# Reordering the start of a fused encoder layer on eight cores: when the third input tile, the diagonal blocks and the output weights are loaded or built

**Profiler page.** The page is one execution under the profiler, slowest core; times in us unless marked ns, Lnnn a source line. Parts: engine busy times, 40 slices in busy tenths (PEclk is TensorE's granted clock), DMA queues, the critical chain, the costliest instruction groups (busy, mean ns, idle before and its releaser), DMA issues.

```text
span 1207.8 us, 28755 instructions; the slowest of 8 cores (1198.8 to 1207.8 us)
## 1 busy us (share of the span) xinstructions
PE 1144.2 (95%) x9548; PEld 550.7 (46%) x9548; DVE 853.7 (71%) x1610; ACT 689.7 (57%) x1029; POOL 276.2 (23%) x410
## 2 busy tenths in 40 slices
PE   2799999999999999999999999999999999999985
PEld 0444444444444444444444444444444444444442
DVE  4534767858576785867678586777858677785877
ACT  3435565756466575646657564565756556574654
POOL 4101121312112131221213122121222212122225
PEclk9999999999999999999999999999999999999998
DMA  9983325224343523435352343525234352522424
GB/s 212 206 150 89 91 89 159 107 104 113 123 127 116 159 99 123 106 126 127 114 163 102 118 110 123 127 106 165 85 126 109 125 140 106 158 58 88 117 81 175
DMA packets 61488, 148.61 MB, mean 123 GB/s; under 512 B 7456, under 2 KB 40480, under 8 KB 59168
## 3 DMA queue, kind: packets, MB, share of 16 engines
q1 hardware_dynamic: 58752, 138.75, 37.8%
q0 software_dynamic: 2016, 7.87, 4.0%
q10 hardware_dynamic: 576, 0.15, 0.1%
HBM read 85.66 MB, written 33.55 MB: 99 GB/s over the span
## 4 chain that ended last, share of the span: by engine, by line
PE 77%; DVE 9%; issue 6%; DMA 4%; ACT 2%; POOL 1%; DVEq 0%; ACTq 0%; SPq 0%; POOLq 0%
PE ps L432 17%; PE ps L443 15%; PE ps L589 15%; PE ps L544 9%; PE ps L494 8%; PE ps L513 4%; PE ps L524 3%; DMA sb_Wp<-w_in 2%; PE ps L485 2%; DMA sb_XT<-xT 2%; DVE sb_XTOK L968 1%; PE ps L533 1%; PE ps L556 1%; ACT sb_PT L693 1%; DVE sb_PT L860 1%
## 5 line engine op out<-in xcount | busy, mean ns | idle before, releaser
L432 PE MATMUL ps<-sb_XN,sb_Wp 128*128 128x512 bf16 x1152 | 269.1, 379 | 1.4
L443 PE MATMUL ps<-sb_XN,sb_Wp 128*128 128x512 bf16 (+1 forms) x1024 | 232.5, 376 | 2.7 <-ACT sb_TH L677 2.1
L693 ACT ACTIVATE sb_PT<-ps 128x1024 bf16<-128x1024 f32 x188 | 191.6, 1022 | 71.8 <-PE ps L513 71.5
L432 PEld LDWEIGHTS ps<-sb_XN,sb_Wp 128*128 128x128 bf16 x1152 | 106.2, 98 | 133.9 <-issue 20.6
L860 DVE TENSOR_TENSOR sb_PT<-sb_PT,sb_ET 128x1024 bf16<-128x1024 bf16 x192 | 139.6, 754 | 29.3 <-ACT sb_PT L693 29.2
L1037 POOL TENSOR_TENSOR sb_MA<-sb_TO,sb_SGA 128x256 bf16<-128x256 f32 x128 | 90.3, 706 | 301.5 <-DVE sb_TO L874 295.2
L743 ACT ACTIVATE sb_TH<-sb_XTOK 128x1024 bf16<-128x1024 f32 x60 | 63.3, 1055 | 163.0 <-DVE sb_XTOK L968 129.0
L443 PEld LDWEIGHTS ps<-sb_XN,sb_Wp 128*128 128x128 bf16 x1024 | 95.8, 98 | 113.6 <-issue 12.6
L975 DVE SCALAR_TENSOR_TENSOR sb_XTOK<-sb_XTOK,sb_SS,sb_fgb 128x1024 f32<-128x1024 f32 x60 | 90.7, 1512 | 77.0 <-POOL sb_SS L1046 77.0
L589 PE MATMUL ps<-sb_Wo,sb_MTC 128*128 128x512 bf16 x512 | 131.1, 379 | 0.0
L589 PE MATMUL ps<-sb_Wo,sb_MTA 128*128 128x512 bf16 x496 | 127.5, 379 | 0.8 <-ACT sb_PT L693 0.5
(11 more groups left out here) (101 smaller groups left out, 1446.1 us busy)
## 6 DMA issues: line engine op xcount, KB each, us to landing
sb_R<-sb_HB SPq DMA_DIRECT2D x256, 135.0 KB, 3.3
sb_XT<-xT SPq DMA_DIRECT2D x15, 2048.0 KB, 8.5
sb_XTOK<-xtok SPq DMA_DIRECT2D x60, 512.0 KB, 3.4
y<-sb_XTOK SPq DMA_DIRECT2D x60, 512.0 KB, 2.7
sb_Wp<-w_in POOLq DMA_DIRECT2D x9, 512.0 KB, 28.0
sb_XT<-xT SPq DMA_DIRECT2D x4, 512.0 KB, 8.0
sb_R<-xT SPq DMA_DIRECT2D x1, 2048.0 KB, 17.6
sb_Wo<-w_out POOLq DMA_DIRECT2D x4, 512.0 KB, 24.5
```

The lines of the kernel that those rows point to most:

```text
L432: m = t.matmul(P, lhsT=weight(kc, c0, 128), rhs=xn_of(stage[1], kc, x0, 512), start=(kc == 0), stop=(kc == KC - 1))
L443: m = t.matmul(out, lhsT=weight(kc, c0, 128), rhs=x, start=(kc == 0), stop=(kc == KC - 1))
L693: a.activation(out=PT[:, i % 2, kb, :, :], in_=PSA[:, b:b + 2, :], func=AF.Exp, scale=0.125, bias=kbias[:, kcol:kcol + 1] if edge else 0.0 ...
```

**Starting point.**

- three timed runs: 1208.66, 1234.72, 1276.88 us (median 1234.72)
- the profiled execution: 1209.44 us, span 1207.8 us
- cores in it: 1198.8 to 1207.8 us, granted clock 0.993 to 0.995
- TensorE busy: 1144.2 us, 95%
- VectorE, ScalarE, GpSimd busy: 853.7 us (71%), 689.7 us (57%), 276.2 us (23%)
- TensorE busy in the first 13.2 us, the next 33.0 us, the next 40.8 us: 1.21, 14.57, 40.8 us
- DMA engines' busy share in the same three stretches: 0.85, 1.01, 1.03 and 0.98

**Task.**

```python
h = rms_norm(x, norm_g)                       # over the 1024 channels
proj = h @ w_in                               # 1024 x 2816
q, k, v, g_attn, u_conv, g_conv = jnp.split(proj, SPLITS, axis=-1)
# 8 query heads, 2 key/value heads of 64; |t-s| <= 128, ALiBi penalty, a sink logit per head
attn = windowed_gqa(q, k, v, sink)
# GLU -> depthwise convolution, width 31 -> LayerNorm over 512 channels -> swish
conv = conformer_conv(u_conv, dw_w, dw_b, ln_g, ln_b)
mix = jnp.concatenate([attn * jax.nn.silu(g_attn), conv * jax.nn.silu(g_conv)], axis=-1)
y = rms_norm(x + mix @ w_out, final_g)
```

**Change tried.** On SyncE the norm constants `ng` are loaded first. Unit 0 comes in two loads of 1 MB and not four of 512 KB, and slice 0 of the input weights is issued behind the first, slice 1 behind the second. Unit 2 is not issued before slice 4 has landed, and the stages that work on it stand later in the lists of TensorE, ScalarE and VectorE. GpSimd builds the diagonal blocks only once VectorE has found the root of unit 1, and issues the output weights only once the sixteen copies of `R` of the first window have landed.

```diff
@@ -59,22 +59,22 @@
 PE_FIRST = (
     "ss0@4 ss1 ss2 ss3",
     "rb@3 ss0@4 ss1 ss2 ss3 k@0 v@1 rb+1@6 gl0@2 gv0@5 gl1@7 gv1@0 gl2@1 gv2@2 gl3@5 gv3@3",
-    "k@7 v@0 gl0@1 gv0@2 gl1@5 gv1@3 ss0@4 ss1 gl2@7 gv2@0 ss2 ss3 gl3@1 gv3@2 q0@5 q1@3 q2@6 q3@7 "
-    "ga0@0 ga1@1 ga2@2 ga3@5 gc0@0 gc1@1 gc2@2 gc3@3")
+    "k@7 v@0 gl0@1 gv0@2 gl1@5 gv1@3 gl2@7 gv2@0 gl3@1 gv3@2 q0@5 q1@3 q2@6 q3@7 "
+    "ss0@4 ss1 ga0@0 ss2 ss3 ga1@1 ga2@2 ga3@5 gc0@0 gc1@1 gc2@2 gc3@3")
 ACT_FIRST = (
     "sq0 sq1 sq2 sq3",
     "sq0 sq1 sq2 sq3 ke ve gt0 gt1 gt2 gt3",
-    "sq0 sq1 ke ve et sink gt0 gt1 sq2 sq3 gt2 gt3 qe0 qe1 qe2 qe3 gat0 gat1 gat2 gat3 gct0 gct1 gct2 gct3")
+    "ke ve et sink gt0 gt1 gt2 gt3 sq0 sq1 qe0 qe1 qe2 qe3 sq2 sq3 gat0 gat1 gat2 gat3 gct0 gct1 gct2 gct3")
 DVE_FIRST = (
     "va vb vc vd",
     "xn0 xn1 xn2 xn3 va vb vc vd xs+1 xn0+1 xn1+1 xn2+1 xn3+1 gu0 gu1 gu2 gu3",
-    "et gu0 gu1 gu2 half gu3 va vb vc vd gad0 gad1 gad2 gad3 gcd0 gcd1 gcd2 gcd3")
+    "et gu0 gu1 gu2 half gu3 gad0 va vb gad1 vc vd gad2 gad3 gcd0 gcd1 gcd2 gcd3")
 POOL_FIRST = (
     "w0 w1 w2 w3 w4 w5 w6 w7 w8 w9 dg0 dg1 dg2 dg3 w10 w11 w12 w13",
     "",
     "")
 SP_FIRST = (
-    "ldt ldt+1 c",
+    "ng ldt ldt+1 c",
     "",
     "ldt R")
 
@@ -307,7 +307,7 @@
 
 
         s_const = {n: sem("c_" + n) for n in ("ng", "dww", "cvec", "kb", "id", "id32", "sink", "fg")}
-        s_w, s_x0 = [sem("w%d" % i) for i in range(14)], [sem("x0_%d" % i) for i in range(4)]
+        s_w, s_x0 = [sem("w%d" % i) for i in range(14)], [sem("x0_%d" % i) for i in range(2)]
         s_memset, s_iota, s_dg = sem("memset"), sem("iota"), sem("dg")
         s_identb, s_half, s_df = sem("identb"), sem("half"), sem("df")
         s_dabs, s_mask, s_esink = sem("dabs"), sem("mask"), sem("esink")
@@ -369,15 +369,20 @@
                                         ("sink", esink[:], sink_d.to_broadcast([128, 8])),
                                         ("fg", fgb[:], fg_d.to_broadcast([128, D]))):
                         h.dma_start(out=dst, in_=src).then_inc(s_const[n], 16)
+                elif kind == "ng":
+                    h.dma_start(out=ng[:], in_=ng_d).then_inc(s_const["ng"], 16)
                 elif kind == "ldt":
                     if x == 0:
-                        for p in range(4):
-                            h.dma_start(out=XT[:, 2 * p:2 * p + 2, :].rearrange("p k c -> p (k c)"),
-                                        in_=xT_d[0, :, 1024 * p:1024 * p + 1024]).then_inc(s_x0[p], 16)
+                        for p in range(2):
+                            h.dma_start(out=XT[:, 4 * p:4 * p + 4, :].rearrange("p k c -> p (k c)"),
+                                        in_=xT_d[0, :, 2048 * p:2048 * p + 2048]).then_inc(s_x0[p], 16)
                     else:
                         if x >= 2:
 
                             released(h, ("rb", 0 if x == 2 else x - 1, ()))
+                        if x == 2:
+
+                            h.wait_ge(s_w[4], 16)
                         h.dma_start(out=x_of(x)[:, :, :].rearrange("p k c -> p (k c)"),
                                     in_=xT_d[x, :, :]).then_inc(s_xr if x == 1 else s_xt, 16)
                 elif kind == "R":
@@ -606,7 +611,7 @@
                         released(a, ({"gt": "gv", "gat": "ga", "gct": "gc"}[kind], x, ix))
                 return TH[:, n % 3, :]
 
-            for n, dst, src in (("id", identf, ident_d), ("id32", id32, id32_d), ("ng", ng[:], ng_d),
+            for n, dst, src in (("id", identf, ident_d), ("id32", id32, id32_d),
                                 ("dww", dww, dww_d.rearrange("p a b -> p (a b)"))):
                 a.dma_start(out=dst, in_=src).then_inc(s_const[n], 16)
             for kind, x, ix, _ in act_walk:
@@ -633,7 +638,7 @@
                 elif kind == "sq":
                     p = ix[0]
                     if x == 0:
-                        a.wait_ge(s_x0[p], 16)
+                        a.wait_ge(s_x0[p // 2], 16)
                     elif p == 0:
                         if x == 1:
                             a.wait_ge(s_xr, 16)
@@ -986,13 +991,13 @@
                 if kind == "w":
 
 
-                    if x == 0:
-                        for p in range(4):
-                            g.wait_ge(s_x0[p], 16)
+                    if x < 2:
+                        g.wait_ge(s_x0[x], 16)
                     elif x == 5:
                         g.wait_ge(s_xr, 16)
                     elif x == 10:
-                        g.wait_ge(s_xt, 16)
+
+                        g.wait_ge(s_R, 256)
                     if x < 10:
                         first, width = slices[x]
                         g.dma_start(out=Wp[:, KC * first:KC * (first + width)],
@@ -1004,6 +1009,8 @@
                     if x == 0:
                         g.wait_ge(s_const["id32"], 16)
                         g.wait_ge(s_const["dww"], 16)
+
+                        g.wait_ge(s_newton, root_upto(-2))
                     g.tensor_tensor(out=DG[:, 4 * x:4 * x + 4, :, :].rearrange("p c m o -> p (c m) o"),
                                     in0=id32.unsqueeze(1).to_broadcast([128, 32, 32]),
                                     in1=dww[:, 32 * x:32 * x + 32].unsqueeze(2).to_broadcast([128, 32, 32]),
```

**Forecast.** The prediction took TensorE to bound the kernel (1144.2 of 1207.8 us). Its terms, 6 - 3 - 1 - 2, came to about no change, likeliest 1208 us against 1208.66 us, range 1201 to 1242 us.

**Effect.**

| | before | after |
|---|---|---|
| median of 20 runs | 1208.65 us | 1206.45 us |
| lowest and highest | 1206.46, 1392.91 us | 1204.64, 1207.99 us |
| profiled execution, its span | 1209.44, 1207.8 us | 1206.46, 1204.8 us |
| spans of the eight cores | 1198.8 to 1207.8 us | 1198.4 to 1204.8 us |

What follows compares the result with a forecast made beforehand.

Steps and rivals of the forecast that it cites:

- The shift was held up by the multiplies: At the start, VectorE's 4.65 us shift ended at 31.29, when GpSimd's four diagonal multiplies ended; removing this gives about 4 us.
- Unit 2 shares full DMA engines with slices 3 and 4: At the start, unit 2's load shared full DMA engines with weight slices 3 and 4; delaying it brings slice 4 some microseconds earlier.
- Three waits, 7.4 us at most: TensorE's waits before its first unbroken stretch: 3.39 us for unit 1's root, 2.87 and 1.15 us for weight slices.
- Together 6 us: Estimated gain at the start from freeing the shift and from moving unit 2 away from slices 3 and 4.
- 3 for the copy: Cost of 3 us in the sum, for VectorE's copy into XN meeting GpSimd's diagonal multiplies at the start.
- 1 for unit 0: Cost of about 1 us at the start: unit 0's second half is squared in one go after it lands.
- If the copy is held for the 7.54 us of the multiplies, 3 to 5 us are gone: VectorE's copy into XN held, unit 1 normalised later, GLU banks free later: 3 to 5 of the 6 us lost.
- 2 us more behind unit 3, because of the output weights: Output weights load while unit 3 loads, adding 2 us to TensorE's wait of 2.09 us there.

**Why the prediction was right in its range and wrong in its sum.**

The forecast was 1208 us, "about no change", with a range of 1201 to 1242 us; the time is 1206.45 us against 1208.65, a small gain that is clear of noise (0.9976 to 0.9991). A range of 41 us, opened upward because three runs of the kernel before spread to 1276.88 us, would have held almost any outcome, so that it came true says little. The main cause of the gain is that two limits on the start were moved together: VectorE's root of unit 1 no longer waits for GpSimd's diagonal multiplies and is found 2.9 us earlier, and the weight slices land earlier (slice 4 at 37.6 and not 44.5 us, mean of eight cores). The key projection of unit 1 is read 3.5 us earlier for it (45.25 against 48.79 us). With the multiplies put back early, the slices landed as early, the root was late, and the kernel took 1210.15 us. With the wait of the multiplies for the root alone added to the kernel before, the root was early, the slices landed as late as before, and it took 1209.85 us. Neither keeps any gain.

Point by point:

- "The shift was held up by the multiplies": right. The shift, an integer operation at the start of the root, took 0.23 us on all eight cores after (3.41 to 4.72 before), and 3.72 to 5.10 us when only the wait of the multiplies for the root was taken out again. By the Trainium skill (SBUF — State Buffer, "SBUF: two separate sides"), VectorE, in a two-port mode or with two inputs in SBUF, and GpSimd take a shared pair of ports as an exclusive lock, and the one that starts first has it for its whole instruction. The copy that ran as soon as the first multiply had ended agrees with it; the shift was held for longer than the multiply it met, until the fourth had ended.
- "Unit 2 shares full DMA engines with slices 3 and 4": right for slice 4, and the smaller part of what the slices gained. With unit 2 issued early again slice 4 landed 3.1 us later (40.7 us) but slice 3 did not (33.6 against 34.0 us), five cores waited 2.2 to 4.0 us for a slice, and the key projection came 1.05 us later; the cores ended no later for it (1200.7 against 1200.6 us on the mean of the runs). The other 3.8 us of slice 4 and all of slice 3's 6.0 us come, by elimination, from the new order of the norm constants, of unit 0's loads and of the first slices, which the prediction counted only as a cost.
- "Three waits, 7.4 us at most": this holds for core 2. In the kernel before cores 0 and 4 waited for no slice there; they had waited 4.49 and 5.98 us for the root, and their granted clock from 30 to 50 us was 0.83.
- "Together 6 us", less 3 for the copy and 1 for unit 0, leaves 2 us at the start: too little. The start gained 3.5 us. The root moved by 2.9 us on the mean, as its shift was 3.8 us shorter and unit 0's own root began 0.8 us later ("about 1 us later" was well put), and behind it a new wait of 2.02 us for VectorE took the place of the one for slices.
- "If the copy is held for the 7.54 us of the multiplies, 3 to 5 us are gone": this step failed by its size. VectorE's copy into XN, behind the root, was held for 1.71 us (2.13 against 0.42) on every core. It got through when the first of the four multiplies ended, whereas the shift of the kernel before had waited for the last. The price was about 1.7 us and not 3 or more. An estimate from these numbers, 3.5 + 1.7 + 0.8 = 6.0 us, bears out the 6 us before costs.
- "2 us more behind unit 3, because of the output weights": wrong. On the slowest core the four loads of output weights were issued from 76.54 us on, and the last landed at 93.9 us, 2.1 us after unit 3 was issued (91.84). On six of the eight cores the two overlap so, by 0.4 to 3.2 us, and it cost nothing that shows: from issue to first square unit 3 took 9.9 us on the mean both before and after.
- What the prediction had not seen: of the 3.5 us that the start gains 2.1 us arrive at the end, on the mean of all cores over the runs. In the trace of the kernel after the late core of each pair, the one that ends last, took 357.3 us from window 1 to window 6 and its neighbour 354.2 us. It loads its units in 8.4 to 11 us and not in 8 until it is 3 to 5 us behind its neighbour, and ScalarE, GpSimd and at last TensorE wait for them. With ScalarE's first square of a unit moved behind four other stages the kernel after took 1203.03 us, and late and early cores then needed the same 354.2 us. But the kernel before pays for late units as well: with the same move it took 1205.40 us, and the difference between the two kernels stayed near what it was (2.4 and 2.2 us). So this wait is real, and it does not account for the part of the gain that is missing.

Two kinds of error crossed: the costs that were feared came out smaller (1.7 us for 3, nothing for 2), and part of what the start gained did not arrive, for which the sum had no term. That the forecast came within 1.6 us of the time is in part luck.

What stays open: where the rest of the 3.5 us goes. TensorE's granted clock has a part in it in the traces: from 1150 to 1185 us it was 0.90 on three cores after and 0.95 to 0.96 on all others in both kernels, which is, as an estimate, 0.7 us on the mean of eight cores, and whether that is chance of one trace is not shown. The traces' clocks of two cores have no common zero, so that the neighbour's load at the same time is what lengthens a load is inferred, from the load times that return to 8 us once the pair is some 5 us apart. It does not explain why one core of the pair then loads in 8 us. By the Trainium skill (HBM Reference, "Specifications (TRN2)"), the two cores of a pair share the bandwidth of one memory domain; in no run here did a core load with its neighbour idle. The norm constants, the two loads of unit 0 and the place of the first slices were not tried alone.

**What to carry to other kernels.**

When a start waits on two things in turn, price each with the other in place: each part alone was worth nothing here, both together 3.5 us at the first unbroken stretch. Do not judge a start by the core that the page shows: follow marks on all cores to the end, and compare the granted clock of each stretch before a difference between two traces is put down to a wait. Here a clock of 0.97 against 1.00 over 55 us was worth 1.7 us, nearly as much as the whole change. And a load whose consumer stands early in an in-order engine's list should have that consumer moved behind work that is ready; that one move was worth over 3 us in both kernels, more than the change itself.

**What the runs showed of the hardware.**

- A fast VectorE operation that met a row of GpSimd multiplies waited 1.7 us or 4.4 us for the same kind of row (3.2 to 4.5 us over the cores of the kernel before). The copy came 0.1 us after the first multiply began and ran when that one ended; the shift came during the second or third and waited until the fourth had ended (31.29 against 31.19 us in the kernel before). The scalar-tensor-tensor operations that read PSUM beside it kept their 0.74 us each.
- A TensorE wait can cost more than its length. Behind waits of 4.86 and 5.50 us the granted clock of a 4 us stretch was 0.50 and 0.81, and 32 matmuls took 6.05 us against 4.08 us at full clock. A wait broken into 2.87 and 1.15 us was followed by matmuls at full clock on core 2 of the kernel before. The same wait need not do the same on each core: behind 2.02 us for VectorE in the kernel after the clock fell on cores 2, 5 and 7 (0.91 from 30 to 50 us) and stayed at 1.00 on the other five.
- A distance of about 5 us between the cores of a pair comes back wherever the first square stands early: its median was 5.0 us in 31 runs of the kernel before, 5.1 us in 20 runs of the kernel after and 4.7 us in 12 runs of the kernel before with the multiplies later, and 1.6 and 2.3 us in the two kernels whose first square came later.
